# Two-layer diffusion backbone on eight cores: another order of norms and projections at the beginning of layer 1

**Profiler page.** How to read it: one execution, slowest core, us unless ns; L and a number is a source line. 1 busy time by engine, 2 the same in 40 slices (tenths; PEclk the granted TensorE clock), 3 DMA queues, 4 the chain that set the end, 5 groups by cost and what they waited for, 6 DMA issues and landing times.

```text
span 728.2 us, 15303 instructions; the slowest of 8 cores (725.9 to 728.2 us)
## 1 busy us (share of the span) xinstructions
PE 669.8 (92%) x5336; PEld 642.9 (88%) x5336; DVE 388.2 (53%) x875; ACT 267.6 (37%) x577; POOL 26.3 (4%) x21
## 2 busy tenths in 40 slices
PE   3569979999999999999999999999899698999995
PEld 2468879899999999989999999999799598999995
DVE  0346766657656567646644632435445784564423
ACT  4333653343533443424342422114334453233222
POOL 0000000000000000000000000000016500000000
PEclk9999998999999999999999999999999989999998
DMA  8675311031131311331133595433377256677671
GB/s 245 221 209 198 117 59 59 30 117 59 59 117 59 118 59 59 117 117 59 59 117 116 173 293 203 132 130 117 94 211 205 85 160 186 199 227 207 197 232 30
DMA packets 27770, 99.12 MB, mean 136 GB/s; under 512 B 2992, under 2 KB 4656, under 8 KB 27568
## 3 DMA queue, kind: packets, MB, share of 16 engines
q1 hardware_dynamic: 27552, 95.51, 41.8%
q10 hardware_dynamic: 144, 2.63, 1.2%
HBM read 97.61 MB, written 0.52 MB: 135 GB/s over the span
## 4 chain that ended last, share of the span: by engine, by line
PE 77%; DVE 9%; issue 6%; ACT 4%; DMA 2%; DVEq 1%; SPq 1%; POOL 0%; ACTq 0%; POOLq 0%
PE pp L1500 17%; PE pp L1502 16%; PE pp L1501 16%; PE pp L1510 12%; PE pS L1634 3%; PE pM L1538 2%; PE pS L1620 2%; DMA xo<-xo_in 2%; PE pS L1621 2%; PE pp L1645 1%; PE pp L1646 1%; DVE kS L1102 1%; PE pS L1538 1%; PE pp L1578 1%; DVE hf L1133 1%
## 5 line engine op out<-in xcount | busy, mean ns | idle before, releaser
L1500 PE MATMUL pp<-hS,ws 128*128 128x256 f32 (+2 forms) x768 | 241.8, 315 | 4.1 <-DVE hS L714 2.2
L1502 PE MATMUL pp<-hS,ws 128*128 128x256 f32 (+2 forms) x768 | 238.6, 311 | 0.0
L1501 PE MATMUL pp<-hS,ws 128*128 128x256 f32 (+2 forms) x768 | 238.1, 310 | 0.0
L1500 PEld LDWEIGHTS pp<-hS,ws 128*128 128x128 f32 x768 | 145.6, 190 | 8.2 <-issue 8.1
L1501 PEld LDWEIGHTS pp<-hS,ws 128*128 128x128 f32 x768 | 146.0, 190 | 0.1
L1502 PEld LDWEIGHTS pp<-hS,ws 128*128 128x128 f32 x768 | 145.9, 190 | 0.0
L828 ACT ACTIVATE ws<-raw 128x1024 fp32r<-128x1024 f32 x52 | 54.9, 1056 | 30.9 <-PE pp L1502 30.8
L1121 DVE TENSOR_TENSOR ws<-raw,ws 128x1024 fp32r<-128x1024 f32 x47 | 57.3, 1220 | 10.9 <-ACT ws L828 10.8
L987 ACT ACTIVATE tg<-pp 128x384 f32<-128x384 f32 (+2 forms) x48 | 18.3, 384 | 94.0 <-PE pp L1502 71.4
L1417 DVE TENSOR_TENSOR pt<-pS,pt 128x512 fp32r<-128x512 f32 (+1 forms) x56 | 31.4, 608 | 21.4 <-ACT pt L1044 21.4
L1500 PE MATMUL pp<-yS,ws 128*128 128x384 f32 (+1 forms) x128 | 40.2, 314 | 0.0
(11 more groups left out here) (198 smaller groups left out, 1053.1 us busy)
## 6 DMA issues: line engine op xcount, KB each, us to landing
raw<-wt SPq DMA_DIRECT2D x108, 512.0 KB, 4.6
mid<-wt SPq DMA_DIRECT2D x29, 512.0 KB, 5.0
more<-wt SPq DMA_DIRECT2D x29, 512.0 KB, 5.0
early<-wt SPq DMA_DIRECT2D x6, 512.0 KB, 5.9
xs<-xs_in SPq DMA_DIRECT2D x4, 642.0 KB, 8.6
x<-xs_in ACTq DMA_DIRECT2D x1, 2568.0 KB, 17.1
xo<-xo_in SPq DMA_DIRECT2D x4, 254.0 KB, 10.1
out<-h_own SPq DMA_DIRECT2D x2, 256.0 KB, 2.9
```

What stands on the lines that cost most here:

```text
L1500: pe.matmul(o, hi, a[:, 0, k, c], start=first, stop=False)
L1501: pe.matmul(o, hi, a[:, 1, k, c], start=False, stop=False)
L1502: last = pe.matmul(o, lo, a[:, 0, k, c], start=False, stop=end)
```

**Old kernel.**

| what | value |
|---|---|
| median of 3 runs | 732.76 us (731.01 to 733.55) |
| span of the profiled execution, slowest core | 728.2 us |
| TensorE matmul busy | 669.8 us (92%) |
| VectorE busy | 388.2 us (53%) |
| ScalarE busy | 267.6 us (37%) |
| GpSimd busy | 26.3 us (4%) |

**Task.**

```python
for l in range(DEPTH):
    hx = rms_norm(x, norm_w[l]) * (1.0 + scale_x) + shift_x
    hc = rms_norm(ctx, norm_w[l]) * (1.0 + scale_c) + shift_c
    px = project(hx, w_in[l])
    pc = project(hc, w_in[l])
    ...
    attn_x = latent_attention(q_x, k_x, v_x, k_c, v_c, attn_sink[l])
    out_x = mixer_output(px, attn_x, conv_w[l], w_a_out[l], w_b_out[l], w_o[l])
    if not last:
        attn_c = context_attention(q_c, k_c, v_c, attn_sink[l])
        out_c = mixer_output(pc, attn_c, conv_w[l], w_a_out[l], w_b_out[l], w_o[l])
        ctx = ctx + gate_c * out_c
    x = x + gate_x * out_x
return rms_norm(x, final_norm_w)
```

**Patch.** The latents' norm steps move from single steps beside the last four context products and pairs beside q to pairs behind the context products 3 to 6; the reciprocal of the latents' root mean square, the modulation and `own` move one product forward. v and k of the latents come directly behind q's first two tiles and the context's sum; the context's norm is made in two halves, the first behind k of the latents, the second behind q's last tile. v and k of the context then follow the first two filled slots, and one filled slot comes behind them.

```diff
                 qs = [queries(pair) for pair in range(3)]
-                it += [wc[0], ("stat", 1, 0), wc[1], wc[2], ("rstd", 1, 0)]
+                it += [wc[0], ("stat", 1, 0), wc[1], ("rstd", 1, 0)]
                 while due:
                     it.append(("modsum", due.pop(0)))
-                it += [("modv", 1, 0, 3 * KT), wc[3], ("own",)]
+                it += [("modv", 1, 0, 3 * KT), wc[2], ("own",)]
                 qs.append(queries(3))
                 for n in range(KT // 2):
-                    it += [wc[KT // 2 + n], ("norm", 1, 0, n, n + 1)]
-                it += qs[0][0] + qs[1][0] + [("stat", 1, 1), ("table",), ("norm", 1, 0, 4, 6)]
-                it += qs[2][0] + [("norm", 1, 0, 6, 8), ("rstd", 1, 1)] + qs[3][0] + [("norm", 1, 1, 0, KT)]
+                    it += [wc[3 + n], ("norm", 1, 0, 2 * n, 2 * n + 2)]
+                it += [wc[KT - 1]] + qs[0][0] + qs[1][0] + [("stat", 1, 1), ("table",), ("rstd", 1, 1)]
+                it += [v[0], k[0], ("norm", 1, 1, 0, KT // 2)] + qs[2][0] + qs[3][0] + [("norm", 1, 1, KT // 2, KT)]
                 fill(2)
-                it += [v[0], k[0]]
+                it += [v[1], k[1]]
                 fill(1)
-                it += [v[1], k[1]]
                 keys = k[0][1]
```

**Outcome.** Slower: a run takes 0.98% more time than it did.

The change made the kernel slower. Beside the kernel before at 731.88 us, the ratio is 1.0098 with a 95% interval of 1.0067 to 1.0129, that is 7.2 us (0.0098 x 731.88); the two executions that this ratio rests on took 737.62 and 740.00 us. Timed again beside 731.42 us, the same kernel took 738.56 us, ratio 1.0104 (1.0084 to 1.0125), 7.6 us. Some executions of every kernel run at a lowered clock and take longer: the ratios leave them out, the medians do not, and the profile shown is of the second set because that of the first was such an execution.

What follows compares the result with a forecast made beforehand. TensorE was taken to bound the kernel, waiting for VectorE at the context's sum. 732.76 + 3 (later sum) + 0.5 (context's v), less about 0.5 (norms in gaps), gave 735.8 us, range 731.8 to 739.0.

Steps and rivals of the forecast that it cites:

- a sum 2 to 4.5 us later, about 3 us in the total, would result: At the context's sum: eight latents' norms, not three, stand ahead, so its matmul comes 2 to 4.5 us after 582.27.
- The extra 0.5 us taken off for norms that slip into gaps: On VectorE: norms slip into its gaps, taking about 0.5 us off the forecast total.
- the split norm of the context costs perhaps 0.5 us: At the context's v: the context's norms queue on VectorE behind the rope of k, costing perhaps 0.5 us.
- GpSimd's pass sets the length of a norm cycle: Beside the context products: lowerings wait for GpSimd's 2.34 us pass; a second norm lengthens the cycle from 4.81 to about 5.4 us.
- nothing behind the sum refunds the wait: Behind the context's sum: TensorE was busy through all of 583 to 592.5, so nothing there refunds the wait.
- the lower clock costs what it did: After the pause at the context's sum: the lower clock, 0.78 over 9.5 us, should cost about what it does now.
- The other side, norms fitted into VectorE's gaps (730 us): At the context's sum: reciprocal 4 us sooner, norms in VectorE's waits, pause shrinks 2 to 3 us; chance of faster 0.17.

**Why the prediction was wrong.**

The direction was right and the size was not: 3 us more were forecast, with 3 us for a later context sum and 0.5 for a stall at the context's v, less 0.5 for gaps; 7.2 to 7.6 us were measured. Both terms were sized too small.

**The main cause.** TensorE waits for VectorE's last add of the context's squares. All eight latents' norm steps now stand ahead of that add on VectorE, instead of three, and each pair is held while GpSimd runs its 2.4 us split pass. With only the latents' half of the change (the reciprocal and the own norm sooner and the eight norm steps in pairs, with the old order behind the sum) the kernel took 736.07 us (ratio 1.0071, 1.0048 to 1.0094), and the way from the latents' sum to the context's took 36.48 us for 31.82 us before, 4.66 us more, just as in the whole change. With only the reciprocal and the own norm put sooner, and the norms left, it took 731.25 us, ratio 0.998 (0.9956 to 1.0003), and that way took 32.50 us; so 3.98 us of it belong to the norm steps.

**The step that a sum 2 to 4.5 us later, about 3 us in the total, would result: mis-sized, 4.66 us.** It put a cycle, from VectorE's residual add of one context product to the next, at about 5.4 us for 4.81 before, with one cycle more, and took the reciprocal as about 4 us sooner. The three later cycles measured 5.34 to 5.37 us, as forecast. The first measured 7.17 us, because the scalings as well as the add of squares fell into two of GpSimd's passes: two scalings took 3.28 us instead of 1.14. The four cycles make 23.2 us where three made 15.4 us (5.71, 4.84 and 4.81), and the earlier start gave 3.2 us back (the own norm ended 11.05 us after the first product's residual add, for 14.25 before): 23.2 less 15.4 less 3.2 is 4.6 us. The reciprocal did begin 4.35 us sooner after that add, but the two small modulation instructions behind it, with both inputs in SBUF, then met a GpSimd pass and took 1.48 us instead of 0.25. Without the added norms the earlier start brought nothing to the sum (32.50 us for 31.82), so the 3.2 us are an item of this account and not a gain that stands by itself. The extra 0.5 us taken off for norms that slip into gaps was not there: from the own norm to the last product VectorE stood idle only 0.28 to 0.74 us at a time, and otherwise worked or was held inside an instruction.

**The step that the split norm of the context costs perhaps 0.5 us: mis-sized, 2.8 us.** The prediction saw the queue on VectorE behind the rope of k, and priced the half steps too low. The rope, the rotation by position of the latents' k, started at 601.08, the first half of the norm, two ropes of q and the second half followed on VectorE, and the last lowering started at 611.93, when TensorE had been at v since 607.29. v and k of the context took 8.56 us for 5.78. Put in front of v and k of the latents as one piece, into the 8.36 us in which VectorE stood, the norm let them take 5.78 us again, and the kernel took 735.68 us, 3 us less than the changed kernel. Splitting it also made ScalarE copy the core's own tokens twice (1.07 us); the prediction missed this, and no wait in the trace ends on it.

**That GpSimd's pass sets the length of a norm cycle: right, and shown by taking the pass away.** With the split passes on VectorE (1.22 us each) the first cycle fell from 7.17 to 5.49 us and a later one from 5.35 to 4.81 us, and two lowerings from 2.82 to 1.15 us. The kernel gained nothing by it (737.5 and 738.3 us), as VectorE then had the passes itself and the sum came only 1.77 us sooner. The Trainium skill, page "SBUF — State Buffer", section "SBUF: two separate sides", says that a VectorE instruction with two SBUF inputs and a GpSimd instruction that reads SBUF share a pair of ports, that whichever starts first has it for the whole instruction, and that the other waits. The trace agrees: the add of squares (two SBUF inputs) took 2.21 us beside a pass, for 0.41 alone, while the residual add from PSUM took 0.48 us beside one.

**That nothing behind the sum refunds the wait: right for most of it.** TensorE was busy there already. With the latents' half of the change alone the passage behind the sum took 25.19 us, 0.92 less than before, against 4.66 lost ahead of it.

**That the lower clock costs what it did: right in the sum, though a spell was missed.** From the context's sum the granted clock was 0.50 for about 5 us in both kernels, the lower of TensorE's two levels, 1.2 GHz for 2.4. A second spell came that the prediction did not see: TensorE stood 3.16 us ahead of the last context product and then did it at a mean of 0.62. By the trace it cost nothing, as VectorE was the later one: its last residual add had no idle time ahead of it. The windows of the changed kernel (busy times, then clock) show both:

```profile
575.88:580.33 4.45, 4.45 (x25) 4.45 (x26) 3.72 (x7) 2.38 (x4) 1.71 (x1) 0.62 0.39 118
...
589.10:594.00 4.90, 4.90 (x15) 4.72 (x16) 2.92 (x7) 1.76 (x2) 0.00 (x0) 0.51 0.98 385
```

**The other side, norms fitted into VectorE's gaps (730 us):** it fell. The gaps after the own norm were 0.74 us at most, the time held inside instructions can hold no further work, and a gap of 8.36 us was opened behind the sum, where the list had nothing for it but the rope that waited.

**What stays open.** Why the latents' half alone gave back 0.92 us behind the sum was not looked into. And the passage in one profiled execution and the timed difference agree only to 1 or 1.5 us: the whole change cost 7.09 us within the passage against 7.2 to 7.6 us timed and its latents' half 3.74 against 5.2, but with the reciprocal and own norm alone sooner the passage was 0.96 us longer, and with VectorE doing the split passes in the kernel before 1.47 us longer, both with no difference in the time.

**What to carry to other kernels.**

Count the work of the second engine that stands in the list ahead of the instruction on which the bottleneck waits; here five norm steps moved there cost about 4 us, although they left a place where that engine seemed busier. Where GpSimd works beside VectorE, as here, a VectorE pass with two SBUF inputs is priced by the GpSimd pass that it will meet, and not by its own length (2.82 us for 1.15 us): first see in the trace how many of them it meets. And in a kernel where every engine walks one list, place a norm ahead of an item that waits for TensorE, not behind it: here the context's norm cost 2.8 us at v and k of the context when it stood behind the rope of k, in halves, and nothing there when it stood in front.

**What the runs showed of the hardware.**

- GpSimd did not get in between VectorE instructions with two SBUF inputs that followed each other closely. Its pass, shown as starting at 563.28 within VectorE's eight own-norm instructions (561.87 to 564.07), took 3.03 us instead of 2.35 to 2.40, and ended 2.2 us after them, so it had got on by 0.2 us at most in the 0.79 us beside them. The kernel before shows the same (3.02 us, and 2.2 us after them).
- With VectorE doing the split passes in the kernel before, a pause of 3.45 us at the context's sum was followed by full clock (1.00), and a wait of 2.34 us later in the same kernel by 0.56 over 3.9 us. Pauses of 4.96 and 5.04 us at the sum were followed by 0.50 for about 5 us, and a wait of 3.16 us ahead of the last context product by a mean of 0.62 over it. So the length of the pause alone did not tell which way the clock went. The kernel with the shorter pause took the same time (ratio 1.0003): what it won at full clock behind the sum it gave back in the 2.34 us wait and the slower stretch behind it.
